# Prompt attention: the order of ScalarE's exponentials and evacuations

### What is the reference?

```python
def masked_softmax(s, mask):
    s = jnp.where(mask, s.astype(jnp.float32), NEG)
    e = jnp.where(mask, jnp.exp(s - jnp.max(s, axis=-1, keepdims=True)), 0.0)
    return e / jnp.maximum(jnp.sum(e, axis=-1, keepdims=True), 1e-30)
...
    s_w = jnp.einsum('bqgrd,bwgd->bqgrw', qg, kw.astype(f32))
    p_w = masked_softmax(s_w, m_w[None, :, None, None, :])
    o_w = jnp.einsum('bqgrw,bwgd->bqgrd', p_w, vw.astype(f32))
...
    o = g[..., 0:1] * o_c + g[..., 1:2] * o_s + g[..., 2:3] * o_w
```

### Which lines change?

ScalarE's order in iteration t becomes: first exponential of t+1, first evacuation of t, second exponential of t+1, second evacuation of t. Each exponential repeats the waits that stood ahead of the pair; the wait for the values of t-2 now stands between the first exponential and the first evacuation. No other engine's program is touched, and the instructions are the same in number and size.

```diff
--- before.py
+++ after.py
@@ -1635,7 +1635,7 @@
                 nc.scalar.activation(kswap[HD - g * HD:P - g * HD], Z[g * HD:(g + 1) * HD, ZKV + 4, 0:LP], ACT.Copy).then_inc(sem("nsa_ks"), 1)
 
 
-            def exponentials(t):
+            def exponential_of(t, q):
                 j, g = t // 2 % TT, t % 2
                 w = (j + 1) * P
                 if t >= 3:
@@ -1643,19 +1643,19 @@
                 if t >= 2:
                     act.wait_ge(sem("nsa_p"), 2 * (t - 1))
                 act.wait_ge(sem("nsa_max"), t + 1)
-                for q in range(2):
-                    nc.scalar.activation(PB[t % 3][:, q * LP:q * LP + w], PS[:, 2 * g + q, 0:w], ACT.Exp, scale=HD ** -0.5,
-                                         bias=pst[:, g, 1, q:q + 1], accum_out=pst[:, g, 2, q:q + 1]).then_inc(sem("nsa_exp"), 1)
-
-            exponentials(0)
+                nc.scalar.activation(PB[t % 3][:, q * LP:q * LP + w], PS[:, 2 * g + q, 0:w], ACT.Exp, scale=HD ** -0.5,
+                                     bias=pst[:, g, 1, q:q + 1], accum_out=pst[:, g, 2, q:q + 1]).then_inc(sem("nsa_exp"), 1)
+
+            exponential_of(0, 0)
+            exponential_of(0, 1)
             for t in range(NTL):
-                if t + 1 < NTL:
-                    exponentials(t + 1)
                 w = (t // 2 % TT + 1) * P
                 pt = PTB[t % 2]
-                if t >= 2:
-                    act.wait_ge(sem("nsa_pv"), t - 1)
                 for q in range(2):
+                    if t + 1 < NTL:
+                        exponential_of(t + 1, q)
+                    if t >= 2 and q == 0:
+                        act.wait_ge(sem("nsa_pv"), t - 1)
                     act.wait_ge(sem("nsa_pt"), 2 * t + 1 + q)
                     nc.scalar.activation(pt[:, 4 * q * P:4 * q * P + w], PS[:, 6 + q, 0:w], ACT.Copy).then_inc(sem("nsa_ptev"), 1)
```

### Where does the old version spend its time?

The page is one execution under the profiler, slowest core; times in us unless marked ns, Lnnn a source line. Parts: engine busy times, 40 slices in busy tenths (PEclk is TensorE's granted clock), DMA queues, the critical chain, the costliest instruction groups (busy, mean ns, idle before and its releaser), DMA issues.

```text
span 1164.0 us, 19165 instructions
## 1 busy us (share of the span) xinstructions
PE 1097.6 (94%) x7598; PEld 860.3 (74%) x7598; DVE 686.2 (59%) x1463; ACT 333.0 (29%) x785; POOL 307.1 (26%) x346
## 2 busy tenths in 40 slices
PE   7899999878999799999998998999999999999995
PEld 5677777654557577788886876888878888778884
DVE  4743332688887687788884356454465444654235
ACT  2111110625774355445453023211111111000005
POOL 7300000164648677767841011000020000000000
PEclk9899999877999999999999998999999999999998
DMA  9733331145404666777645113221122212321102
GB/s 354 284 148 148 149 147 56 49 191 143 126 2 160 254 272 257 290 308 306 273 183 200 37 73 145 86 95 73 72 79 101 72 72 74 126 100 40 60 1 77
DMA packets 36839, 165.30 MB, mean 142 GB/s; under 512 B 4968, under 2 KB 15816, under 8 KB 27608
## 3 DMA queue, kind: packets, MB, share of 16 engines
q1 hardware_dynamic: 25304, 94.78, 22.3%
q0 software_dynamic: 11312, 69.38, 15.5%
q10 hardware_dynamic: 144, 0.04, 0.0%
HBM read 158.84 MB, written 9.24 MB: 144 GB/s over the span
## 4 chain that ended last, share of the span: by engine, by line
PE 83%; DVE 8%; ACT 4%; POOL 2%; DMA 2%; issue 1%; ACTq 0%; DVEq 0%; POOLq 0%
PE PS L366 80%; PE PS L1147 1%; ACT ringreg L1660 1%; PE PS L1193 1%; ACT trunk L1847 1%; DMA ringreg<-in_w_ada_dram 1%; POOL zreg L671 1%; DVE w L2422 1%; DMA sreg<-in_cmp_dram,idxc 1%; POOL sreg L650 1%; DVE sreg L2208 1%; DVE sreg L2108 0%; DVE creg L2108 0%; ACT sreg L1527 0%; DVE ringreg L2187 0%
## 5 line engine op out<-in xcount | busy, mean ns | idle before, releaser
L366 PE MATMUL PS<-mixreg,w 128*128 128x272 f32 (+1 forms) x596 | 139.8, 387 | 9.9 <-DVE mixreg L2103 4.2
L366 PE MATMUL PS<-creg,ringreg 128*128 128x272 f32 (+1 forms) x564 | 144.4, 400 | 3.6 <-ACT creg L1535 2.9
L366 PEld LDWEIGHTS PS<-mixreg,w 128*128 128x128 f32 x596 | 110.7, 196 | 31.9 <-issue 8.3
L366 PEld LDWEIGHTS PS<-creg,ringreg 128*128 128x128 f32 (+1 forms) x564 | 104.7, 188 | 33.3 <-issue 10.1
L366 PE MATMUL PS<-zreg 128*32 128x128 f32 (+4 forms) x832 | 107.3, 327 | 2.4 <-ACT ringreg L1647 2.0
L366 PE MATMUL PS<-creg,w 128*128 128x256 f32 (+1 forms) x432 | 104.8, 388 | 0.0
L366 PE MATMUL PS<-mixreg,ringreg 128*128 128x272 f32 (+1 forms) x404 | 100.4, 400 | 1.0 <-DVE sreg L2440 1.0
L366 PEld LDWEIGHTS PS<-creg,w 128*128 128x128 f32 x432 | 81.0, 191 | 14.7 <-issue 2.3
L366 PEld LDWEIGHTS PS<-mixreg,ringreg 128*128 128x128 f32 (+1 forms) x404 | 75.2, 189 | 17.8 <-DVE sreg L2440 1.5
L366 PE MATMUL PS<-mixreg,sreg 128*128 128x272 f32 x352 | 87.2, 395 | 0.0
L366 PEld LDWEIGHTS PS<-zreg 128*32 128x32 f32 (+2 forms) x832 | 72.9, 143 | 18.3 <-issue 7.8
(11 more groups left out here) (394 smaller groups left out, 1936.4 us busy)
## 6 DMA issues: line engine op xcount, KB each, us to landing
ringreg<-in_w_ada_dram SPq DMA_DIRECT2D x24, 1024.0 KB, 7.3
ringreg<-in_w_f_dram SPq DMA_DIRECT2D x22, 1024.0 KB, 4.8
ringreg<-in_w_in_dram SPq DMA_DIRECT2D x11, 1024.0 KB, 4.9
ringreg<-in_w_f_dram SPq DMA_DIRECT2D x8, 704.0 KB, 4.3
creg<-in_w_f_dram SPq DMA_DIRECT2D x8, 704.0 KB, 6.7
sreg<-in_win_dram SPq DMA_DIRECT2D x8, 512.0 KB
out_dram<-in_win_dram SPq DMA_DIRECT2D x1, 4064.0 KB
trunk<-in_x_t_dram SPq DMA_DIRECT2D x4, 544.0 KB, 5.4
```

What stands on the lines that cost most here:

```text
L366: return nc.tensor.matmul(o, lhsT, rhs, start=start, stop=stop, **kw)
```

### What were the times without the change?

| | before |
|---|---|
| median of three runs | 1165.59 us (1165.34 to 1168.35) |
| the profiled execution's own time | 1165.77 us |
| its span | 1164.0 us |
| TensorE busy | 1097.6 us, 94% |
| ScalarE busy | 333.0 us, 29% |
| chain that ended last, TensorE's share | 83% |
| exponentials of the stage (L1647), 64 of them | first at 279.4 us, last at 355.1 us |
| evacuations of the stage (L1660), 64 of them | median 434 ns, last at 359.6 us |

### What happened to the run time?

New time over old: 1.0217, so slower.

The changed kernel took 1194.1 us (median of four runs, 1185.11 to 1195.8) against 1166.45 us before. The ratio over the runs is 1.0217, with a 95% interval of 1.0186 to 1.0248, and the two medians lie 27.65 us apart: the changed kernel is slower. The profiled execution of the changed kernel took 1193.55 us, its span is 1191.8 us, and its mean granted clock is 0.961 (0.971 before).

What follows compares the result with a forecast made beforehand. It took the stage as bound by a loop through TensorE and ScalarE; 0.6 plus 0.7 less 0.45, about 0.8 us per tile, gave some 25 us over 32 tiles. Forecast: 1190 us, 8 times in 10 between 1180 and 1203.

Steps and rivals of the forecast that it cites:

- the direction and the dependence: Slower, chance 0.90: the second exponential of t+1 stands behind the first evacuation of t; scores of t+3 wait for it.
- the loop: Values, first half turned, first evacuation, second exponential, scores, values again: about 0.8 us more per tile, some 25 us.
- an exponential of 0.6 us: On ScalarE, the second exponential of the next tile, hidden before, joins the loop: 0.6 us per tile.
- scores of 0.7 us: On TensorE, the score products, hidden before and issued ahead of the values, join the loop: 0.7 us per tile.
- a second turning of 0.45 us: On TensorE, the second half's turning leaves the loop, taking 0.45 us per tile off the sum.
- a falling clock: On TensorE, a worse case: the clock falls with the gaps, adding tens of us more.
- nothing to win, and nothing given back: Exponentials were already hidden, so little to win; nothing behind the stage takes the loss back, TensorE being the chain there too.
- The way to a faster kernel: First evacuation and first exponential start tiles earlier: half of 16.4 us goes, about 1157 us; chance of faster 0.05.

### Why was the prediction right, and which of its terms were not?

**The main cause.** The change made the kernel slower because the second exponential of the next tile now stands behind the first evacuation of this tile, which waits for the turning. The next score products wait for that exponential and block TensorE's queue ahead of the value products. At an undisturbed clock, eight tiles take 24.27 us instead of 19.20 us; TensorE's weight loads for those products waited 30.3 us for exponentials, 3.0 us before. This loop is worth about 19 us. Most of the rest is TensorE's clock, which fell to 1.2 GHz in parts of the new, sparser pattern: with small matmuls put into TensorE's waits the clock stayed at 2.4 GHz behind the first of the stage's four rounds of eight tiles, and the kernel took 1184.22 us instead of 1194.1 us. Of these 9.9 us the rounds account for 7.75 us (100.30 us instead of 108.05 us); the remaining 2 us lie outside the stage and are not explained.

**Right: the direction and the dependence.** The prediction said that the second exponential and the scores would join a loop of turning, evacuation and value products. The chain now goes through exactly these, and with the exponential put still later, behind both evacuations, eight tiles took 26.87 us at the full clock. That kernel had its second evacuation early, so it also shows that the late evacuation is not the main cause. It does end the wait in some tiles whose next scores are narrow: the wait of the weight loads for evacuations is still there, 8.7 us, down from 17.7 us.

**Wrong in size: the loop.** The prediction added an exponential of 0.6 us and scores of 0.7 us per tile, less a second turning of 0.45 us, and came to some 25 us. The rounds show (24.27 - 19.20) / 8 = 0.63 us per tile, about 20 us over 32 tiles, and the kernel with the small matmuls lies 19.1 us by its rounds (18.6 us by the medians) above the one before. The sum came this near by errors that partly cancel; the chain of one round at the full clock, before and after, shows them. Lines of the chain before:

```profile
310.13 1.65 PE PS L366 x12
...
320.04 0.60 PE PS L1147 x4
...
321.22 0.60 ACT ringreg L1660
```

- The scores were put down as wholly hidden before. They were so only where the second evacuation ran beside them: in the tile at 321 us of the kernel before, narrow scores ended at 321.70 and the evacuation at 321.8. The wide ones were longer than an evacuation and already stood on the chain, in pieces like the one of 1.65 us, four score matmuls and eight value matmuls in one. So the products other than the turnings rose from 8.7 to 12.1 us per round, 0.43 us per tile and not 0.7.
- The second turning could not be taken off. In the 512-wide tile at 320 us the chain went from the first half's four turnings to the evacuations, with the second half's turning beside them; the turnings on the chain are 4.3 us per round before and 4.4 us after.
- ScalarE's pieces, with the gaps that the chain calls issue, rose from 3.7 to 8.0 us per round, 0.54 us per tile, near the 0.6 us. But 2.5 us per round of VectorE and GpSimd work, in a narrow tile, went off the chain, 0.31 us per tile that the sum did not have.

**Left out of the sum: the clock.** The prediction named a falling clock only as a worse case of tens of us. It was part of the likely case, and smaller: 7.75 us by the rounds. That the time came near 1190 us was luck in part: the loop was put some 6 us too high (25 against 19 us) and the clock, some 8 us, was left out, and the two errors nearly cancel.

**Right: nothing to win, and nothing given back.** The way to a faster kernel that the prediction named was that first evacuations and first exponentials, freed from waiting for a pair, would start tiles earlier. ScalarE's wait for the turning had been 16.4 us in the stage, so exponentials were not what evacuations waited for, and it rose to 49.8 us. Nothing behind the stage took the time back: its last value product came 26.97 us later (360.28 to 387.25 us), the span is 27.8 us longer.

**Open.** No run put the value products ahead of the score products on TensorE, which would take the new wait out of their way. What exactly lets the clock fall is not settled. Eight tiles with the same instructions kept 1.00 in one round and fell in the next, and one of the four executions, at a mean clock of 0.967, took 1185.11 us, as much as the kernel with the small matmuls, where the others, at 0.960 or 0.961, took 1193.55 to 1195.8 us.

### What carries over to other kernels?

Before two kinds of work are interleaved on one engine, ask for each piece what it waits for and who stands in a queue behind it: an instruction that is ready, put behind one that waits, hands that wait on to everything that depends on it. When a step joins a loop, add only what was not on the chain before: compare it with what ran beside it, tile by tile. Where a change opens gaps on TensorE, look at the granted clock by stretches, and compare stretches at the same clock before the rest of the loss is explained.

### What was unexpected in the hardware?

**Two products side by side.** Two score products with 64 rows each, on the two halves of the partitions, take no longer than one: from the start of the scores to the value products behind them it is 1.06 us for both together in the changed kernel (346.69 to 347.75 us), and 1.05 us for one alone (346.26 to 347.31 us) in a kernel whose first product waited only for the first exponential. Splitting the wait makes the second run alone, and the round was 24.22 us instead of 24.27 us. The Trainium skill, in "TensorEngine Tiling (Array Packing)", section "Key Properties", says that tiles of the array work independently and can run matmuls in parallel; this trace agrees, with 1.06 us for the pair.

**The clock after short waits.** In the changed kernel TensorE's waits ahead of the scores were 0.66 us (before 311.96) and 0.71 us (before 314.17), and after them the clock fell. The stretches around the fall (from:to and its length; busy us, with the number of instructions, of TensorE, its weight loads, VectorE, ScalarE and GpSimd; granted clock, DMA share, GB/s):

```profile
311.00:312.00 1.00, 0.34 (x4) 0.10 (x3) 0.34 (x3) 0.72 (x5) 0.00 (x0) 1.00 0.55 190
312.00:313.00 1.00, 1.00 (x9) 0.50 (x9) 0.90 (x4) 0.53 (x3) 0.80 (x2) 1.00 0.11 35
313.00:314.00 1.00, 0.47 (x4) 0.24 (x2) 0.93 (x3) 0.61 (x3) 0.08 (x1) 1.00 0.00 0
314.00:316.00 2.00, 1.83 (x8) 0.66 (x8) 1.05 (x5) 0.81 (x5) 1.09 (x2) 0.59 0.00 0
316.00:318.00 2.00, 1.44 (x10) 0.81 (x6) 1.39 (x4) 0.98 (x4) 0.00 (x0) 0.50 0.00 0
```

A score matmul of 384 columns took 0.85 us there (at 314.17) and 0.59 us at the full clock (at 343.72). Gaps alone do not decide it: with the second exponential behind both evacuations the waits ahead of the scores were longer, 0.83 to 1.15 us around 342 to 351 us, and the clock stayed at 1.00. The Trainium skill, in "TensorE: Matmul & The Clock Gate", section "A second HAM failure mode: psum-queue depth-cycling", tells of a kernel whose frequent short idles between groups of matmuls made the clock swing between its two levels; the fall here after waits of about 0.7 us agrees with it, and the run that kept 1.00 with longer waits shows that such waits need not do so.
